# Router products on tokens times norm weights, with the reciprocal root applied to the logits

## The edit

TensorE transposes and multiplies `x * gain` in place of the normed tokens, and the reciprocal root is multiplied in when the router's bias is added to the logits. VectorE writes `x * gain` to `h2` without waiting for the root; ScalarE scales it in place into the normed tokens, after it has evacuated the two transposed halves, and stores it then. The transposes of tile i - 1 and the router products of tile i - 2 stand between the projection steps of the last tiles. The sums of squares write their unused elementwise output to SBUF (`dump1`) in place of the PSUM tile that the router products use. Two weight slots share one semaphore.

```diff
@@ tiles and semaphores
+        dump1 = at("dump1", [P, D], f32, Z + 20)
+        TWOS = (RAW + 1) // 2
-        raw_in = [sem(f"raw_in{j}") for j in range(RAW)]
+        raw_in = [sem(f"raw_in{j}") for j in range(TWOS)]
-            eng.wait_ge(raw_in[n % RAW], 16 * (n // RAW + 1))
+            eng.wait_ge(raw_in[n // 2 % TWOS], 32 * (n // 2 // TWOS + 1))
@@ SyncE
-                sp.dma_start(raw[n % RAW][:, :], moe_w[NP * g + p, k]).then_inc(raw_in[n % RAW], 16)
+                sp.dma_start(raw[n % RAW][:, :], moe_w[NP * g + p, k]).then_inc(raw_in[n // 2 % TWOS], 16)
@@ ScalarE
-                act.activation(wide[:, :], x[:, i, :], ACT.Square, accum_out=ss[:, 4 * n + i:4 * n + i + 1]).then_inc(sumsq, 1)
+                act.activation((wide, dump1, wide)[n][:, :], x[:, i, :], ACT.Square, accum_out=ss[:, 4 * n + i:4 * n + i + 1]).then_inc(sumsq, 1)
                 if i + 1 < NT:
                     act.wait_ge(x_add, 6 + i)
                     squares(1, i + 1)
-                act.wait_ge(h_ok, NT + i + 1)
-                act.dma_start(h2_d[i * P:(i + 1) * P], h2[:, i, :]).then_inc(h2_st, 16)
                 for half in range(2):
                     tr_evac(2, i, half)
+                act.wait_ge(rstd_ok, NT + i + 1)
+                act.activation(h2[:, i, :], h2[:, i, :], ACT.Copy, scale=rstd[:, NT + i:NT + i + 1]).then_inc(h2_ok, 1)
+                act.wait_ge(h2_ok, i + 1)
+                act.dma_start(h2_d[i * P:(i + 1) * P], h2[:, i, :]).then_inc(h2_st, 16)
@@ VectorE
-            add_out(1, 0)
-            for i in range(NT):
-                if i < 3:
-                    add_out(1, i + 1)
-                dve.wait_ge(rstd_ok, NT + i + 1)
-                norm(1, i, h2[:, i, :])
+            for i in range(NT):
+                add_out(1, i)
+                dve.wait_ge(x_add, NT + i + 1)
+                dve.tensor_tensor(h2[:, i, :], x[:, i, :], gain[:, :], ALU.mult).then_inc(h_ok, 1)
                 if i >= 1:
                     for half in range(2):
                         tr_lo_of(2, i - 1, half)
...
             dve.wait_ge(lg_ps, 1)
-            link(dve.tensor_tensor(L, bank[6][:, 0:144].rearrange("p (i n) -> p i n", i=NT),
-                                   rbias.unsqueeze(1).broadcast_to([P, NT, NR]), ALU.add))
+            dve.wait_ge(rstd_ok, 2 * NT)
+            for i in range(NT):
+                ins = dve.scalar_tensor_tensor(out=L[:, i, :], in0=bank[6][:, i * NR:(i + 1) * NR], scalar=rstd[:, NT + i:NT + i + 1],
+                                               in1=rbias, op0=ALU.mult, op1=ALU.add)
+            link(ins)
@@ TensorE
-            piece_ready(PRE - 1)
-            for i in range(NT):
-                pe.wait_ge(x_add, i + 1)
-                for q in range(4):
-                    step_T((P_OUT + 4 + q) % SPLIT, q, i, hT, KT, bank)
-                if i >= 2:
-                    pe.wait_ge(h_ok, NT + i - 1)
-                    transposes(2, lambda k: h2[:, i - 2, k * P:(k + 1) * P], i - 2)
-
-            pe.wait_ge(wr_lo_ok, 1)
-            pe.wait_ge(sumsq, 8)
-
             def router(i):
                 pe.wait_ge(tr_lo, 18 + 2 * i)
...
-            router(0)
-            for i in range(2, NT):
+            def h2_T(i):
                 pe.wait_ge(h_ok, NT + i + 1)
                 transposes(2, lambda k: h2[:, i, k * P:(k + 1) * P], i)
-                router(i - 1)
+
+            piece_ready(PRE - 1)
+            for i in range(NT):
+                pe.wait_ge(x_add, i + 1)
+                for q in range(4):
+                    step_T((P_OUT + 4 + q) % SPLIT, q, i, hT, KT, bank)
+                if i >= 1:
+                    h2_T(i - 1)
+                if i == 1:
+                    pe.wait_ge(wr_lo_ok, 1)
+                if i >= 2:
+                    router(i - 2)
+            h2_T(NT - 1)
+            router(NT - 2)
             router(NT - 1).then_inc(lgT_ps, 1)
@@ TensorE, experts, gate_up (down likewise, with 4 + f)
                 for q in range(4):
-                    for g in range(2):
-                        landed(pe, raw_of(p, g, q))
+                    landed(pe, raw_of(p, 0, q))
```

More of the change, by code:

```diff
@@ L157, in build @@
                              "lgT_ps", "lgT_ok", "map_oh", "map_ps", "map_ok", "slot_ok", "ohs_ok")]
-        h2_st, zero_st, xg_zero = sem("h2_st"), sem("zero_st"), sem("xg_zero")
+        h2_ok, h2_st, zero_st, xg_zero = sem("h2_ok"), sem("h2_st"), sem("zero_st"), sem("xg_zero")
         xg_in = [sem(f"xg_in{r}") for r in range(2)]
@@ L1189, in down @@
                 for f in range(2):
-                    for g in range(2):
-                        landed(pe, raw_of(p, g, 4 + f))
+                    landed(pe, raw_of(p, 0, 4 + f))
                     for half in range(2):
```

## The computation

```python
def rmsnorm(x, g):
    xf = x.astype(jnp.float32)
    r = lax.rsqrt(jnp.mean(xf * xf, axis=-1, keepdims=True) + EPS)
    return (xf * r).astype(x.dtype) * g

    x = x + merged @ w_out[l]
    h2 = rmsnorm(x, ffn_norm_g[l])
    x = x + hier_moe(h2, ...)          # router logits: t @ w_rg + b_rg, t @ w_re + b_re
return rmsnorm(x, final_norm_g)
```

## Baseline

| what | value |
| --- | --- |
| median of 3 runs | 738.69 us (735.8 to 738.88) |
| the profiled execution | 737.97 us, span 736.1 us |
| busy TensorE, VectorE, ScalarE, GpSimd | 85%, 34%, 29%, 7% of the span |
| DMA, mean over the span | 220 GB/s |
| last projection tile ends on TensorE, at | 434.1 us |
| ScalarE copies the router's sum, at | 447.70 us |
| first expert product, at | 478.73 us |

### Profiler output for the unedited kernel

One profiled execution on the slowest core, in us unless ns is written; L12 is line 12 of the kernel. 1 busy time (PEld: TensorE's weight loads), 2 busy tenths in 40 slices (PEclk: granted clock), 3 DMA queues, 4 the chain that ended last, 5 costly groups with the idle time before them and its releaser, 6 DMA issues.

```text
span 736.1 us, 8272 instructions
## 1 busy us (share of the span) xinstructions
PE 624.4 (85%) x2948; PEld 393.5 (53%) x2948; DVE 253.3 (34%) x590; ACT 215.9 (29%) x451; POOL 48.9 (7%) x65
## 2 busy tenths in 40 slices
PE   2899999999999999999899895299999998777730
PEld 2788888566666666878777675133333332222210
DVE  3413212466754553333562345411111111111135
ACT  4314232556544553344222132011111111111102
POOL 3010000000000000000000010110101010000035
PEclk9999999999999999999999896589999999999995
DMA  7595232101000003322239947379999999999966
GB/s 278 189 356 202 88 111 86 57 29 30 28 29 30 28 30 101 108 92 86 86 108 392 386 169 288 138 284 407 410 410 410 410 410 410 410 410 410 411 238 228
DMA packets 47461, 161.67 MB, mean 220 GB/s; under 512 B 6545, under 2 KB 7729, under 8 KB 47425
## 3 DMA queue, kind: packets, MB, share of 16 engines
q1 hardware_dynamic: 40176, 139.69, 50.1%
q0 software_dynamic: 4624, 13.11, 4.8%
q10 hardware_dynamic: 2624, 8.39, 2.9%
HBM read 150.13 MB, written 15.24 MB: 225 GB/s over the span
## 4 chain that ended last, share of the span: by engine, by line
PE 70%; DMA 17%; DVE 6%; issue 2%; ACT 2%; SPq 1%; POOL 1%; POOLq 0%; ACTq 0%
PE bank L944 53%; PE wide L944 13%; DMA raw<-moe_w 11%; DMA x<-x_in 3%; PE wide L1056 2%; PE bank L959 1%; DMA xg<-h_d,ismall 1%; DMA h_d<-h 1%; SPq L305 1%; DMA y_g<-y_d,ismall 1%; PE bank L1182 1%; DVE hid L896 1%; DVE hid L894 1%; DVE hidT L901 1%; DVE w_lo L618 1%
## 5 line engine op out<-in xcount | busy, mean ns | idle before, releaser
L944 PE MATMUL bank<-raw,xT 128*64 128x512 f32 x512 | 118.4, 603 | 20.2 <-DMA raw<-moe_w 19.0
L618 DVE TENSOR_TENSOR w_lo<-raw_pre,w_hi 128x1024 fp32r<-128x1024 f32 x50 | 61.0, 1223 | 147.5 <-ACT w_hi L426 147.5
L944 PE MATMUL bank<-w_hi,hT_hi 128*128 128x512 f32 (+1 forms) x256 | 104.6, 409 | 3.4 <-DVE w_lo L618 3.4
L944 PE MATMUL bank<-w_lo,hT_hi 128*128 128x512 f32 (+1 forms) x256 | 97.3, 380 | 0.0
L944 PE MATMUL bank<-w_hi,hT_lo 128*128 128x512 f32 (+1 forms) x256 | 97.3, 380 | 0.0
L944 PEld LDWEIGHTS bank<-raw,xT 128*64 128x64 f32 x512 | 37.0, 139 | 98.6 <-issue 97.0
L426 ACT ACTIVATE w_hi<-raw_pre 128x1024 fp32r<-128x1024 f32 x50 | 52.6, 1056 | 122.5 <-PE bank L944 92.6
L944 PEld LDWEIGHTS bank<-w_hi,hT_hi 128*128 128x128 f32 x256 | 48.8, 190 | 33.4 <-issue 25.0
L944 PE MATMUL wide<-raw,hidT 128*64 128x512 f32 x256 | 58.5, 598 | 8.3 <-DVE hidT L901 8.3
L894 DVE TENSOR_TENSOR hid<-bank,sg 128x256 f32<-128x256 f32 x16 | 6.8, 425 | 139.8 <-ACT sg L567 139.8
L944 PEld LDWEIGHTS bank<-w_hi,hT_lo 128*128 128x128 f32 x256 | 48.8, 190 | 9.5
(11 more groups left out here) (183 smaller groups left out, 818.9 us busy)
## 6 DMA issues: line engine op xcount, KB each, us to landing
raw<-moe_w SPq DMA_DIRECT2D x192, 512.0 KB, 16.4
raw_pre<-pre_w SPq DMA_DIRECT2D x50, 512.0 KB, 3.3
y_d<-y_sb ACTq DMA_DIRECT2D x32, 192.0 KB, 5.6
y_d<-zeros POOLq DMA_DIRECT2D x1, 4608.0 KB, 23.5
x<-x_in SPq DMA_DIRECT2D x4, 512.0 KB, 8.6
biasB<-diag_d SPq DMA_DIRECT2D x1, 2048.0 KB, 25.7
x<-x_in SPq DMA_DIRECT2D x1, 2048.0 KB, 16.0
h_d<-h ACTq DMA_DIRECT2D x4, 512.0 KB, 4.6
```

The lines of the kernel that those rows point to most:

```text
L618: dve.tensor_tensor(w_lo[s][:, :], raw_pre[s][:, :], w_hi[s][:, :].bitcast(f32), ALU.subtract).then_inc(lo_done, 1)
L944: return pe.matmul(dst, lhsT, rhs, start=first, stop=last)
```

## Measured

The kernel now needs 0.61% more time.

The changed kernel takes 741.75 us (median of 17 runs, 739.02 to 744.39) against 737.69 us for the kernel before (17 runs, 734.94 to 739.44): 4.06 us more, 0.55% by these medians. The ratio over all runs is put at 1.0061 with a 95% interval of 1.0047 to 1.0075. The profiled execution has a span of 739.2 us, against 736.1.

The account below looks back on a forecast made before the run. The routing hangs on ScalarE's copy, which waits for the last store and last router product. TensorE ends 2.5 us earlier, but the store lands 2.8 us later and logits add 0.3: about +3 us, 741.5 us, range 737.0 to 744.5.

Parts of the forecast that it names:

- what decides: At ScalarE's copy of the router's sum: it waits for last store and last router product; its shift moves the end equally.
- TensorE done near 445 us: Last two transposes and three router groups on TensorE, after the last two evacuations: end near 445, 2.5 us earlier.
- Last projection step ends near 437 instead of 434: Last projection tile on TensorE: two tiles' transposes (0.87 us each) and one tile's router products (about 2 us) go ahead.
- last store issued near 443.5: ScalarE's last store of normed tokens: issued after transposes at about 441, two evacuations and a scaling pass of about 1 us.
- The store's price: Last store, issue to landing: about 6.6 us or more, as weight loads start 2.8 us later too; lands near 450.5.
- The crowding of two late stores: Last two stores of the normed tokens: if they crowd each other, the time is 743 to 745 us instead.
- The four operations for the bias on the logits: Logits behind the router's sum: four operations instead of one add 0.3 us.
- The sum of +3 us: Whole kernel: store landing 2.8 us later and logit operations 0.3 us more, about +3 us, giving 741.5 us.
- the likeliest case: Whole kernel: time within 0.5% of the kernel before, chance 0.54; slower by over 0.5% had 0.36, faster 0.1.
- The way to the other side: Last store meets a freer queue, taking 2 us less, or is issued earlier; TensorE's end decides: 736.5 us, no own chance.
- half as many semaphores for the weights: Expert weight loads behind the routing, at 410 GB/s with TensorE busy 63.5 of 68 us: fewer semaphores give nothing.

## Looking back

### Why the change made the kernel slower, and where the prediction was right and wrong

**The main cause.** ScalarE's copy of the router's sum waits for two things: TensorE's last router product and the landing of the last store of the normed tokens, because its destination lies over those tokens. Before the change both ended together (447.54 us, and the copy at 447.70). The change brought the first forward and pushed the second back, and the later one counts: the products were done at 443.60, the store landed at 449.6, and TensorE stood idle for 6.66 us. That this wait is the cause is shown by taking it away: with the copy in a tile of its own the changed kernel took 734.05 us instead of 741.75, while the same edit in the kernel before made no difference (737.34 us, ratio 0.9997, 0.9979 to 1.0014).

**Why the store came later.** Two transposes and one router group now stand ahead of the last projection step where one transpose stood. The last addition to `x`, from which the last tile's store follows, came 2.67 us later when counted from the first of VectorE's four late additions, an event that puts both profiled executions on one scale. Scaling the tokens on ScalarE, and storing behind the transposes, did not lengthen the way from that addition to the issue: 6.44 us instead of 6.91. With the router groups alone moved back behind the last step, the kernel took 740.16 us and 1.77 us of the 2.67 came back, of which 1.2 us reached the copy.

**Why it took longer.** The store took 7.82 us instead of 6.59 in the two profiled executions. It goes through ScalarE's queue while SyncE's queue brings 512 KB weight loads, at 375 GB/s in all in the stretch of 440 to 450 us. When those loads were held until the stores had landed, the last store took 2.6 us and the kernel 736.56 us: that the loads make most of the price is shown. What added the last 1.2 us is not. The store ahead of it is issued 2.53 us before it instead of 4.99, so that the two have to share the engines with the loads for longer; this is argued, as no run changed that distance alone. And the same code up to the stores gave 6.59 and 7.1 us for the last store in two executions with the old order, and 7.82 and 8.9 us in two with the new one. The last two stores of each, as the view of the stretch 436 to 450 us has them (median us from issue to landing), in the kernel before, in the changed kernel, and in the changed kernel with the copy in a tile of its own:

```profile
h_d<-h ACTq DMA_DIRECT2D x2, 512.0 KB, 7.2
```

```profile
h_d<-h ACTq DMA_DIRECT2D x2, 512.0 KB, 7.8
```

```profile
h_d<-h ACTq DMA_DIRECT2D x2, 512.0 KB, 8.9
```

The Trainium skill ("DMA: Bandwidth & Descriptors", section "Queues, rings and completion order") says that each DMA engine takes turns between the queues that have work, a packet at a time. The traces agree that a store on an otherwise empty queue is still slowed by another queue's loads, 7.82 us against 2.6; they do not show single turns.

**The sum.** Counted from that first late addition, the copy comes 3.43 us later, and the bias on the logits takes 0.43 us more (0.74 instead of 0.31): 3.9 us, beside 4.06 measured between the medians. So close a match is in part luck. On that count the first sigmoid of the experts came 3.2 us later, because the gather and the first expert step took 14.9 us instead of 15.6, and these two together took from 14.9 to 15.7 us in the six profiled executions.

The prediction, point by point:
- It named what decides: the copy waits for the store and for the products, which end together, and a later copy moves the end by as much. Right. The pairs of experts kept their pace: the first sigmoid moved by 1.68 us and the last by 2.07 between the two profiled executions, in which the copy moved by 1.91.
- TensorE done near 445 us. Right: 443.60, which is 445.1 on the scale of the kernel before, as this execution reached the first late addition 1.52 us earlier.
- Last projection step ends near 437 instead of 434, and last store issued near 443.5. Right: the last addition to `x` starts at 436.85 on that scale instead of 434.18, and the issue at 441.77 is 443.3.
- The store's price "about 6.6 us or more", landing at 450.5. This is the term that was mis-sized. 443.5 and 6.6 make 450.1, so the landing has 0.4 us of the "or more" in it; the store took 7.82 us and landed at about 451.1 on that scale, and the copy lost 3.4 us and not 2.8. The crowding of two late stores was named, but only as the bad case of 743 to 745 us.
- The four operations for the bias on the logits, 0.3 us more. Right in the main: 0.43.
- The sum of +3 us was thus 1 us short of the measured 4.06, and the likeliest case, a change within 0.5% (chance 0.54), did not come: the ratio gives 0.61%, with an interval of 0.47 to 0.75%. That the time of 741.5 us is so close to 741.75 is luck: it was counted from a median of three runs, 738.69, where 17 runs gave 737.69, and this error of 1 us made up for the missing one.
- The way to the other side was a last store that meets a freer queue and takes 2 us less, so that TensorE's end near 445 decides: 736.5 us. The condition does not give that time: a store 2 us shorter than forecast would still land at 448.5, far behind 445. With the weights held the store was 5.2 us shorter (2.6 instead of 7.82), and the kernel took 736.56 us; even then the store, and not TensorE, released the copy.
- That half as many semaphores for the weights give nothing was not tried by itself; each expert pair takes 12.88 us in both traces as long as TensorE sets the pace (500.59 less 487.71, and 502.27 less 489.39).

What stays open is the exact gain of the new order once the stores are out of the way: 4.3 us by the ratios of the two kernels with the copy in a tile of its own, 3.3 by their medians, with four runs of one of them. Their traces, counted from the first late addition, show 2.45 us up to the copy and 0.55 in the small products behind it, less the 0.43 of the logits; at the first sigmoid of the experts it is 3.2 us, with 0.65 us of it from the gather and the first expert step, which vary as much between executions.

### What to carry to other kernels

When a wait covers two things that end together, bringing one of them forward gains nothing, and the same edit may push the other back: follow both. Here the gain of the new order was real, and one tile of its own for the sum (2 KB in each partition) or one wait on the weight loads released it, with 734.05 and 736.56 us instead of 741.75. Work moved ahead of the last long step delays all that follows that step, also the stores; and a prefetch that is not needed for 30 us or more should not share the DMA engines with a store on the critical path.

### What the runs showed of the hardware that was not expected

- The same 512 KB store took 2.6 us with the other queue quiet, and the last of the four took 6.6 to 8.9 us among weight loads.
- Eight products of 36 columns took 1.92 us at a granted clock of 0.50 (1.2 GHz) after TensorE had been idle for 6.66 us, and 1.08 us at 1.00 (2.4 GHz) after 0.69 us idle with the copy in a tile of its own. So an idle wait can cost TensorE more than its length. The Trainium skill ("TensorE: Matmul & The Clock Gate", "Part 1: The HAM clock gate") describes these two levels and a fall to the lower one behind idle time; the changed kernel agrees, with 0.50 behind 6.66 us of idle time. Idle time right before does not decide alone, though: the kernel before showed 0.52 in the same products after only 0.81 us idle, and the changed kernel with the weights held showed 1.00 after 1.46 us.
- The stretch of 410 to 420 us, with the first late projection step in it, ran at a mean clock of 0.78 to 0.83 in four of the six profiled executions and at 1.00 in two, in kernels whose code up to there differs by little or nothing. TensorE had been idle before the step for 3.06 to 3.45 us in three of the four; in the fourth it was idle for 2.45 us, as in the two at 1.00. From its first product to the addition the step took 8.45 us in the kernel before and 5.83 in the changed one. So stretches are to be compared from a common event and not from the start of the span.
